# ScalarE takes eleven PSUM banks of linear and memory attention; keys turned one product later; dilated exponentials first

## The edit

- In the loop ScalarE, in place of VectorE, reads eleven of the score banks: levels 1 and 2 (into `amat`) and 8 (`across`), the values of memory attention's four heads (scaled by the inverse sums, which VectorE still computes), and the four output banks. ScalarE also makes the squares of the output (VectorE did), and GpSimd zeroes `amat`. TensorE waits on a semaphore of ScalarE for those banks.
- ScalarE's sigmoids of the third pair of gates come behind the output banks and squares. VectorE's two multiplications by the output's gain (`gate_gain`) move from steps 4 and 5 to behind the loop.
- In the MLA part the transposes of the keys move behind Q7, and their second half behind Q3.
- In dilated attention ScalarE calls an exponential on one element ahead of the loop, and copies Q1 of group RA behind the first head's exponentials instead of ahead of them.

```diff
 T_M = T_DQK + 16 + 4
 SCORES = 37
+
+
+def linear_units():
+
+    units = []
+    for i in range(9):
+        units += [("scores", i)] * (i < EH) + [("values", i - 2)] * (2 <= i < EH + 2) + [("level", i)]
+    return units + [("out", n) for n in range(4)]
+
+
+LINEAR = {u: 2 * MH + n for n, u in enumerate(linear_units())}
+BY_ACT = [n for u, n in LINEAR.items() if u[0] in ("values", "out") or u in (("level", 1), ("level", 2), ("level", 8))]
+
+
+def copied(*u):
+
+    return BY_ACT.index(LINEAR[u]) + 1
 
...
@@ -577,6 +596,9 @@
                     pool.wait_ge(sem("mla_scores"), MH)
                     pool.memset(kmT[0][64:128, :], 0.0).then_inc(sem("key_zero"), 1)
                     pool.memset(kmT[1][0:64, 0:SEQ], 0.0).then_inc(sem("key_zero"), 1)
+                    pool.wait_ge(sem("key_zero"), 4)
+                    pool.wait_ge(sem("group_product"), product_at(MV, 6))
+                    pool.memset(amat, 0.0).then_inc(sem("amat_zero"), 1)
...
-            pool.wait_ge(sem("score_taken"), SCORES)
+            pool.wait_ge(sem("score_taken"), SCORES - len(BY_ACT))
+            pool.wait_ge(sem("score_copied"), len(BY_ACT))
...
+            am3 = amat.rearrange("p (b n) -> p b n", n=P)
+            og3 = o_gla.rearrange("p (t c) -> p t c", c=DM)
+            om_mem = o_mem.rearrange("p (t c) -> p t c", c=DM)
+
+            def ready(*u):
+
+                n = LINEAR[u]
+                act.wait_ge(sem("score_ready"), n + 1)
+                return bank["score"][n % 2]
+
             for i in range(9):
                 if i < 8:
                     level_exp(i)
+                if i == 2:
+                    p = ready("level", 1)
+                    act.wait_ge(sem("amat_zero"), 1)
+                    act.activation(am3[0:64, :, 64:128], p[0:64, :].rearrange("p (b n) -> p b n", n=64),
+                                   ACT.Copy).then_inc(sem("score_copied"), 1)
+                if i == 3:
+                    src = ready("level", 2)[:, 0:256].rearrange("p (b n) -> p b n", n=32)
+                    act.activation(am3[0:32, :, 32:64], src[0:32], ACT.Copy)
+                    act.activation(am3[64:96, :, 96:128], src[64:96], ACT.Copy).then_inc(sem("score_copied"), 1)
                 if i < 2:
                     group_copy(GT, (1, 5)[i])
                 if 1 <= i <= EH:
                     turned(softT[:, 512 * ((i - 1) % 2):512 * ((i - 1) % 2) + 512], 512)
                 if i < EH:
                     exps("mem", i, ((0, 256, 0), (256, 256, 1)))
+                if 2 <= i < EH + 2:
+                    h = i - 2
+                    p = ready("values", h)
+                    act.wait_ge(sem("mem_sum"), h + 1)
+                    for t in range(TT):
+                        ins = act.activation(om_mem[:, t, EV * h:EV * h + EV], p[:, EV * t:EV * t + EV], ACT.Copy,
+                                             scale=st[:, 360 + 2 * h + t:361 + 2 * h + t])
+                    ins.then_inc(sem("score_copied"), 1)
                 if i == 4:
                     act.wait_ge(sem("first_out"), GT + 1)
                     act.wait_ge(sem("second_out"), GT + 1)
                     act.wait_ge(sem("last_out"), GT + 1)
                     act.activation(gate_buf, gate_buf, ACT.Sigmoid).then_inc(sem("gate_sig"), 1)
                 if i == 8:
-                    gate_sigmoid(2)
+                    act.activation(across, ready("level", 8)[:, :], ACT.Copy).then_inc(sem("score_copied"), 1)
+            for n in range(4):
+                act.activation(og3[:, n // 2, 512 * (n % 2):512 * (n % 2) + 512], ready("out", n)[:, :],
+                               ACT.Copy).then_inc(sem("score_copied"), 1)
+            for t in range(TT):
+                act.wait_ge(sem("score_copied"), copied("out", 2 * t + 1))
+                act.activation((junk, qdec)[t], og3[:, t, :], ACT.Square).then_inc(sem("o_squared"), 1)
+            gate_sigmoid(2)
             gate_sigmoid(3)
             for t in range(TT):
                 gate_sigmoid(4, t)
@@ -1007,15 +1064,16 @@
             group_first(RS, by_tokens(rsig)[0])
             turned_dqk(5)
             turned_dqk(4)
+            act.activation(st[:, 397:398], st[:, 399:400], ACT.Exp)
             for s in range(DH // 2):
-                if s == 0:
-                    group_copy(RA, 1)
                 if s == 1:
                     group_first(RA, by_tokens(asig)[0])
                 if s == 3:
                     group_copy(GLU, 5)
                 for h in (2 * s, 2 * s + 1):
                     exps("dil", h, ((0, 384, 0), (384, 384, 1)))
+                    if h == 0:
+                        group_copy(RA, 1)
                 if s == 0:
                     group_copy(RA, 5)
                 if s == 2:
@@ -1491,8 +1549,6 @@
             for i in range(9):
                 if i == 0:
                     group_t1(GT)
-                if i in (4, 5):
-                    gate_gain(i - 4)
                 if i == 1:
                     group_last(MV, vm4[2])
                     group_t3(GT)
@@ -1520,20 +1576,19 @@
                     taken_score(scores(s, i, ((p[:, 256:512], s[:, 256:512], zero, c + 1),), EQ ** -0.5, None))
                     minus(i, "mem")
                 if 2 <= i < EH + 2:
-                    attend("mem", i - 2, lambda t: om_mem[:, t, EV * (i - 2):EV * (i - 1)])
-
-                p = scored()
-                if i == 8:
-                    taken_score(dve.tensor_copy(across, p[:, :]))
-                elif i == 1:
-
-                    taken_score(dve.tensor_copy(am3[0:64, :, 64:128], p[0:64, :].rearrange("p (b n) -> p b n", n=64)))
-                elif i == 2:
-                    src = p[:, 0:256].rearrange("p (b n) -> p b n", n=32)
-                    link(dve.tensor_copy(am3[0:32, :, 32:64], src[0:32]))
-                    taken_score(dve.tensor_copy(am3[64:96, :, 96:128], src[64:96]))
+                    n_score[0] += 1
+                    h = i - 2
+                    dve.wait_ge(sem("mem_exp"), h + 1)
+                    mark(dve.reciprocal(st[:, 360 + 2 * h:362 + 2 * h], st[:, 350 + 2 * h:352 + 2 * h]), "mem_sum")
+                    h, (_, _, z, v), biased = group(GT)[0], temporaries(GT), ckv[:, 0:512]
+
+                if i in (1, 2, 8):
+                    n_score[0] += 1
+                    if i < 8:
+                        dve.wait_ge(sem("score_ready"), LINEAR["level", i] + 1)
                 else:
 
+                    p = scored()
                     k = i - 3 if i else 5
                     mask = bc(lv3[:, k:k + 1, :], [P, 8, 32])
                     src = p[:, 0:256].rearrange("p (b n) -> p b n", n=32)
@@ -1557,11 +1612,10 @@
                     if i + 1 < 8:
                         level_diff(i + 1)
                 if i == 7:
+                    dve.wait_ge(sem("amat_zero"), 1)
                     for k in range(4):
                         q = slice(32 * k, 32 * k + 32)
                         mark(dve.tensor_copy(am3[q, :, q], ad3[q]), "amat")
-                if i == 0:
-                    link(dve.memset(amat, 0.0))
                 if i == 1:
                     group_t2(GT)
                 if i == 5:
@@ -1569,19 +1623,20 @@
                     link(tt(o_mla, o_mla, gate_buf, ALU.mult))
                 if i == 7:
                     gate_take(2)
-            for n in range(4):
-                p = scored()
-                taken_score(dve.tensor_copy(og3[:, n // 2, 512 * (n % 2):512 * (n % 2) + 512], p[:, :]))
+            n_score[0] += 4
             assert n_score[0] == SCORES, n_score
+            for t in range(TT):
+                gate_gain(t)
             gate_take(3)
             for t in range(TT):
-                link(tt(junk, og3[:, t, :], og3[:, t, :], ALU.mult))
-                link(dve.tensor_reduce(st[:, 176 + 4 * t:180 + 4 * t], junk.rearrange("p (h c) -> p h c", c=GV), AX.X, ALU.add))
+                dve.wait_ge(sem("o_squared"), t + 1)
+                link(dve.tensor_reduce(st[:, 176 + 4 * t:180 + 4 * t], (junk, qdec)[t].rearrange("p (h c) -> p h c", c=GV), AX.X, ALU.add))
             mean(st[:, 176:184], st[:, 176:184], GV)
             inverse_root(176, 8)
             o8 = o_gla.rearrange("p (g c) -> p g c", c=GV)
             link(tt(o8, o8, bc(st[:, 184:192].unsqueeze(2), [P, 8, GV]), ALU.mult))
             mark(tt(o_gla, o_gla, r_gla, ALU.mult), "mixer_out")
+            dve.wait_ge(sem("score_copied"), len(BY_ACT))
             gate_apply(2, 2)
             gate_apply(3, 3)
             link(tt(o_mla, o_mla, o_mem, ALU.add))
@@ -2071,14 +2126,17 @@
         @block.tensor
         def _(pe):
             n_unit = {"turned": 0, "score": 0}
+            by_dve = lambda n: n - sum(m < n for m in BY_ACT)
             turned_at = {}
 
             def unit(kind):
 
                 n = n_unit[kind]
                 n_unit[kind] += 1
-                if n >= 2:
-                    pe.wait_ge(sem(kind + "_taken"), n - 1)
```

(17 more changed lines are left out.)

## What the kernel has to compute

```python
# first block: three branches, gated and summed
o_mla = causal_block_attention(q_full, k_full, v_mla, scale)      # k_nope = rms_norm(keys)
og    = gla_chunked(qg, kg, vg, log_a)                            # linear attention with decays, 4 heads of 128 x 256
o_gla = rms_norm(og, g_gla_out) * silu(r_gla)
p_m   = softmax(q_m @ k_m.T * MEM_DQK ** -0.5)                    # memory attention, 4 heads
o_mem = p_m @ v_m
y = gates[0] * o_mla + gates[1] * o_gla + gates[2] * o_mem        # gates = sigmoid(logits + bias)
x = x + y @ w_o                                                   # then the feed-forward
# second block: state space branch, and attention over three dilations of 8 heads
y_a = dilated_attention(q, k, v)                                  # softmax over three groups of keys together
```

## Baseline

| what | value |
|---|---|
| time, median of 3 runs | 945.3 us (945.02 to 945.59) |
| time of the profiled execution, and its span | 943.98 us, 941.6 us |
| TensorE (PE) busy | 926.9 us, 98% of the span |
| VectorE (DVE) busy | 710.9 us, 76% |
| ScalarE (ACT) busy | 226.1 us, 24% |
| GpSimd (POOL) busy | 37.6 us, 4% |
| granted TensorE clock | 9 tenths or more in every slice |

### Profiler output for the unedited kernel

How to read it: one execution, slowest core, us unless ns; L and a number is a source line. 1 busy time by engine, 2 the same in 40 slices (tenths; PEclk the granted TensorE clock), 3 DMA queues, 4 the chain that set the end, 5 groups by cost and what they waited for, 6 DMA issues and landing times.

```text
span 941.6 us, 12480 instructions
## 1 busy us (share of the span) xinstructions
PE 926.9 (98%) x4976; PEld 584.0 (62%) x4976; DVE 710.9 (76%) x1237; ACT 226.1 (24%) x454; POOL 37.6 (4%) x58
## 2 busy tenths in 40 slices
PE   7999999999999999999999999999999999999998
PEld 5954455945555459999844459547864444469544
DVE  4875965589968787967899854888978789674676
ACT  5314422232231232332200011311103212324110
POOL 0400000000003400000000001000000000000000
PEclk9999999999999999999999999999999999999999
DMA  9753431453525624344444437522424244231721
GB/s 329 241 186 123 146 134 45 179 180 107 184 90 139 214 94 166 123 164 180 179 179 178 176 110 234 183 102 90 179 90 178 108 160 179 90 135 46 264 93 45
DMA packets 51960, 141.77 MB, mean 151 GB/s; under 512 B 4320, under 2 KB 8320, under 8 KB 51648
## 3 DMA queue, kind: packets, MB, share of 16 engines
q1 hardware_dynamic: 49152, 134.55, 40.4%
q0 software_dynamic: 2144, 5.84, 2.6%
q10 hardware_dynamic: 608, 0.61, 0.2%
HBM read 138.89 MB, written 2.10 MB: 150 GB/s over the span
## 4 chain that ended last, share of the span: by engine, by line
PE 87%; DVE 10%; ACT 1%; issue 1%; DMA 0%; DVEq 0%; ACTq 0%
PE pair L2149 30%; PE pair L2234 21%; PE pair L2230 16%; DVE arena L1079 7%; PE pair L2496 6%; PE turned L2090 3%; PE score L2496 3%; PE turned L2496 1%; PE score L2589 1%; PE score L2335 1%; PE score L2336 1%; PE score L2658 1%; PE score L2241 0%; DVE ring L1079 0%; PE turned L2576 0%
## 5 line engine op out<-in xcount | busy, mean ns | idle before, releaser
L2149 PE MATMUL pair<-ring,hT 128*128 128x512 f32 (+2 forms) x512 | 214.0, 573 | 0.9 <-ACT hT L695 0.9
L1079 DVE TENSOR_TENSOR arena<-arena 128x256 f32<-128x256 f32 (+5 forms) x326 | 194.2, 610 | 17.0 <-PE score L2496 4.1
L2149 PEld LDWEIGHTS pair<-ring,hT 128*128 128x128 f32 x512 | 95.3, 190 | 102.9 <-issue 97.7
L2234 PE MATMUL pair<-ring,arena 128*128 128x512 f32 x192 | 85.8, 594 | 0.0
L2234 PE MATMUL pair<-ring,hT 128*128 128x512 f32 x184 | 83.6, 595 | 0.1
L2234 PE MATMUL pair<-arena 128*128 128x512 f32 x176 | 79.5, 593 | 0.0
L1079 DVE TENSOR_TENSOR arena<-pair,arena 128x512 f32<-128x512 f32 x60 | 42.2, 704 | 47.2 <-PE pair L2234 26.0
L1079 DVE TENSOR_TENSOR arena<-ring 128x2048 f32<-128x2048 f32 (+1 forms) x39 | 72.3, 1854 | 2.2 <-DMA ring<-in_w_ssm_out 0.9
L2149 PE MATMUL pair<-hT,ring 128*128 128x128 f32 (+1 forms) x448 | 72.6, 322 | 0.2 <-ACT hT L691 0.2
L2149 PEld LDWEIGHTS pair<-hT,ring 128*128 128x128 f32 x448 | 64.6, 191 | 6.8 <-ACT hT L691 1.0
L2230 PE MATMUL pair<-arena 128*128 128x128 f32 x544 | 64.0, 276 | 0.0
(11 more groups left out here) (260 smaller groups left out, 1019.2 us busy)
## 6 DMA issues: line engine op xcount, KB each, us to landing
ring<-in_w_in SPq DMA_DIRECT2D x33, 2048.0 KB, 8.3
ring<-in_w_up SPq DMA_DIRECT2D x8, 2048.0 KB, 8.5
ring<-in_w_down SPq DMA_DIRECT2D x8, 2048.0 KB, 7.8
ring<-in_w_o SPq DMA_DIRECT2D x4, 2048.0 KB, 7.8
ring<-in_w_mem_kv SPq DMA_DIRECT2D x2, 2048.0 KB, 7.7
ring<-in_w_glu SPq DMA_DIRECT2D x2, 2048.0 KB, 7.8
ring<-in_w_ssm_out SPq DMA_DIRECT2D x2, 2048.0 KB, 7.8
ring<-in_w_ukv SPq DMA_DIRECT2D x1, 2048.0 KB, 7.6
```

Of the source, the lines that this page charges most:

```text
L1079: return dve.tensor_tensor(o, a, b, op)
L2149: ins = pe.matmul(o_, s, m, start=a, stop=b)
L2234: ins = pe.matmul(h[bank_], rows[:, k, :], weights[:, k, :], start=not onto and k == 0, stop=k == 3, skip_group_check=True)
```

## Timing with the edit

The kernel now needs 0.57% less time.

The changed kernel takes 939.75 us (median of 4 runs, 938.56 to 940.49) against 945.16 us for the kernel before in the same rounds: ratio 0.9943, 95% interval 0.9927 to 0.9959, so 3.9 to 6.9 us are gained, 5.4 by the medians. The profiled execution took 938.56 us, with a span of 936.6 us.

What follows compares the result with a forecast made beforehand. TensorE, busy 98% of the span, was taken to bound the kernel. Closed waits of 2.1 + 0.4 + 0.4 + 0.9 = 3.8 us, and perhaps 0.2 more, gave 941.4 us, with 8 times in 10 between 940.2 and 943.3.

Steps and rivals of the forecast that it cites:

- only TensorE's gaps count: Whole kernel: VectorE loses some 13 us of work, but only TensorE's gaps that the change closes shorten the time.
- the first wait on the scores: Linear attention, first of two levels: VectorE loses 1.6 us ahead of it, enough to close the longer wait of 1.5.
- The second wait: Linear attention, second level waiting for VectorE to take memory attention's scores: closes too, as more work goes before it.
- nothing takes the gain back: Whole kernel: TensorE's other waits are under 1 us each save the first, at the start, and VectorE gains slack.
- The strongest way to the other side: ScalarE: values behind the sigmoid and two table loads (4.5 us) at two places, some 6 us more waiting, about 947.5; thought unlikely.
- the early exponential in dilated attention: Dilated attention, ahead of the first transposes: the early load saves 1.28 us towards closing TensorE's wait for probabilities.
- 2.1 for the scores: Two levels of linear attention: TensorE's waits for VectorE to take memory attention's scores, 2.1 us together, close.
- the copy of level 8: Output products: TensorE's 0.4 us wait for this copy, behind a gate's bias on VectorE, closes because ScalarE copies at once.
- 0.4 at the keys: Keys' transposes: TensorE's 0.4 us wait for normalised keys is covered by a product put in front.
- 0.9 in dilated attention: Dilated attention's first transposes: TensorE's 0.9 us wait for probabilities closes through the early load and the late copy of Q1.
- small joints around the gated sum: Around the gated sum: perhaps 0.2 us gained, beyond the 3.8 us of waits.

## Looking back

### Why the prediction was wrong: right gaps, priced too low

The main cause of the gain is that TensorE, busy 98% of the span, no longer stands still at five places where it waited for VectorE, and at a sixth, the gated sum, where no wait was listed. From the start of the first transposes to the start of the last products the changed kernel takes 4.90 us less (918.49 against 923.39). With the loop of memory and linear attention put back alone, 3.15 us of them were gone and TensorE's three waits there were back (1.46, 0.70 and 0.45 us as listed); with the keys' order put back alone, 0.67 us. The dilated part holds the other 1.15 us by the distance of starts.

Step by step:

- That only TensorE's gaps count, and not VectorE's relief, was right. With 9 of the 11 banks and the squares given back to VectorE, which then saved 2.6 us of busy time and not 11.4 (the prediction put some 13), the kernel lost only 1.29 us of the 4.90.
- That the zeroing of the lanes (the memset of `amat`) and the copy of level 1 (0.91 + 0.68 us) are enough for the first wait on the scores was right: in that same run only these and the copy of level 8 stayed off VectorE in the loop, and the wait stayed closed. The second wait came back with 0.82 us there, as memory attention's values and the copy of level 2 stood on VectorE ahead of it again.
- That nothing takes the gain back was right. The strongest way to the other side, values standing behind a gate's sigmoid on ScalarE, did not come: the third head's values left PSUM ahead of it, and the fourth's 3 us after ScalarE was free again.
- That the early exponential in dilated attention saves the 1.28 us of the table's load was wrong for the changed kernel. Without that instruction the stretch was the same to 0.01 us, as the load ran 7.7 us ahead of its use by itself. Moving the copy of Q1 behind the first exponentials is enough to close the gap: it no longer stands ahead of the load. What the early exponential is worth with the copy in its old place is not shown.
- The step that failed is the size of the terms. The sum took the waits as they are listed, 2.1 for the scores, 0.4 for the copy of level 8, 0.4 at the keys and 0.9 in dilated attention, 3.8 us in all, and 0.2 for small joints around the gated sum. By the distance of starts they were worth 2.28, 0.55, 0.66 and 1.15, and the gated sum 0.28: 4.92 us where 4.0 were forecast. The listed idle time begins at the modelled end of the product before, but eight recorded products of 512 columns, listed with 3.60 us, let the next instruction start after 3.43. So each gap behind such products was about 0.17 us longer than listed, and a wait shorter than that leaves no idle time in the list: at the gated sum none was listed and 0.23 us were lost between starts. Where products of 256 columns stood ahead, at the scores, the difference was 0.06 to 0.07. The transposes behind some of the gaps took up to 0.06 longer as well.

The Trainium skill, in "TensorE: Matmul & The Clock Gate", Part 2, "Step-by-step: what each phase is for", says that the drain of a matmul overlaps the fill of the next. The starts in the trace agree: 3.43 us apart where 3.60 are listed.

The rest of the miss does not show in that stretch. The medians differ by 5.4 us, and the interval of 3.9 to 6.9 us holds the trace's 4.9. From 945.16 us, 4.9 would have given 940.3, just inside the stated range; the measured median of 939.75 lies 0.5 us lower, below its low end of 940.2. From the 944.87 us that the kernel before took in later rounds, 4.9 would have given 940.0, below the range by itself. What filled the 0.5 us is open. The traces differ by as much outside the stretch: in the changed kernel's the first transposes began 0.46 us earlier, before anything that the change touches, but one trace of each kernel doesn't show whether the medians differ for that reason.

### What to carry to other kernels

Where one engine is nearly always busy, price a closed gap by the distance between the starts of its neighbours, against the same pair where nothing waits, and not by the idle time that is listed. When another engine is relieved, look only at what stands in its order ahead of each bank that the busy engine waits for: two small instructions closed the largest wait, and much of the rest had no effect on it. Before an instruction is put in to preload a table, look in the trace whether the load already runs ahead of the wait, and if not, which instruction ahead of it holds it back.

### What the runs showed of the hardware that was not expected

ScalarE's load of a table runs ahead of the wait of the instruction that needs it: 1.28 us at 795.08, 7.7 us before the first exponential, in the kernel without the extra instruction. In the kernel before, a copy that waited for its product stood ahead of the load, which began at 808.68 us, right behind it; the exponential followed 1.29 us after that:

```profile
808.06 0.60 ACT L708 ACTIVATE arena<-pair 128x512 f32<-128x512 f32 x1 [8.66 <-PE pair L2234]
...
809.97 0.61 ACT L822 ACTIVATE arena<-arena,stats 128x384 f32<-128x384 f32 x1
```

The Trainium skill, in "ScalarE: Activation LUTs", "What ACT_TABLE_LOAD costs", gives 1283 ns for the load, which agrees, and a further drain of about 1380 ns for each switch, of which this trace shows nothing at that place.

Outside the stretch, equal programs differed: the first tile's transposes began between 10.18 and 11.04 us after the span's start in six traces, although the instructions up to there are the same. TensorE's ten first products (x20) show where it comes from: in the kernel before their instructions, from the second on, start 0.21 us apart and all together take 4.63 us; in the changed kernel the starts are 0.21 us apart up to 8.70 us and 0.11 from there, and they take 4.07. Half the distance for the same work is what the clock's two levels, 1.2 and 2.4 GHz, would give, and in all six traces the transposes begin the earlier, the earlier this step comes; but the views give the granted clock as 1.00 in these stretches, so the clock as the cause is inferred. What sets the moment of the step no run shows. From the start of the last products to the end of the span it took between 7.41 us (the kernel before) and 9.52 us (with the keys' order put back). TensorE's last products take 3.62 us of that in each, so the spread lies behind them, where the output's last sums and its stores to memory are left. Why it differs is left open.
